# Recurrent gate products as three rounded products, in a two-part float32 network on one core

**Profiler page.** The page is one execution under the profiler, slowest core; times in us unless marked ns, Lnnn a source line. Parts: engine busy times, 40 slices in busy tenths (PEclk is TensorE's granted clock), DMA queues, the critical chain, the costliest instruction groups (busy, mean ns, idle before and its releaser), DMA issues.

```text
span 3347.6 us, 43698 instructions
## 1 busy us (share of the span) xinstructions
PE 3330.7 (99%) x17468; PEld 2854.1 (85%) x17468; DVE 2083.1 (62%) x2848; ACT 1609.0 (48%) x2160; POOL 173.5 (5%) x241
## 2 busy tenths in 40 slices
PE   8999999999999999999999999999999999999999
PEld 7899888899889888899988888888888877788887
DVE  5567555656767655656667655665655666657564
ACT  5543444445543444434555454454445454454543
POOL 2000000000000000000000000000000321200000
PEclk9999999999999999999999999999999999999999
DMA  8665666565555566565566555555655555565555
GB/s 267 209 196 167 199 182 181 188 185 170 180 181 177 186 185 182 176 202 171 176 194 223 174 192 181 162 168 182 183 187 180 168 170 163 170 209 190 170 183 170
DMA packets 314331, 617.59 MB, mean 184 GB/s; under 512 B 20940, under 2 KB 22804, under 8 KB 313744
## 3 DMA queue, kind: packets, MB, share of 16 engines
q1 hardware_dynamic: 301520, 581.05, 55.5%
q0 software_dynamic: 10336, 27.45, 2.6%
q10 hardware_dynamic: 2272, 6.30, 0.5%
HBM read 608.10 MB, written 6.62 MB: 184 GB/s over the span
## 4 chain that ended last, share of the span: by engine, by line
PE 96%; DVE 2%; ACT 1%; issue 0%; POOL 0%; DMA 0%; SPq 0%; DVEq 0%; ACTq 0%
PE acc L1503 29%; PE acc L1505 29%; PE acc L1504 29%; PE tr L1556 2%; PE tr L1607 2%; PE nm L1643 1%; DVE work L1088 1%; DVE weights_lo L1084 1%; PE sc L1623 1%; PE tr L1632 0%; PE sc L1615 0%; ACT work L868 0%; ACT weights_hi L857 0%; PE nm L1623 0%; PE nm L1598 0%
## 5 line engine op out<-in xcount | busy, mean ns | idle before, releaser
L1084 DVE TENSOR_TENSOR weights_lo<-weights_raw,weights_hi 128x1024 fp32r<-128x1024 f32 x1104 | 1345.2, 1229 | 1026.2 <-ACT weights_hi L857 1021.9
L857 ACT ACTIVATE weights_hi<-weights_raw 128x1024 fp32r<-128x1024 f32 x1104 | 1163.2, 1059 | 1246.2 <-PE acc L1505 1151.0
L1503 PE MATMUL acc<-weights_hi,u_hi 128*128 128x512 f32 x2368 | 941.7, 398 | 2.0 <-DVE weights_lo L1084 1.9
L1505 PE MATMUL acc<-weights_hi,u_lo 128*128 128x512 f32 x2368 | 923.9, 390 | 0.0
L1504 PE MATMUL acc<-weights_lo,u_hi 128*128 128x512 f32 x2368 | 922.7, 390 | 0.0
L1503 PEld LDWEIGHTS acc<-weights_hi,u_hi 128*128 128x128 f32 x2368 | 444.9, 188 | 98.9 <-issue 9.0
L1505 PEld LDWEIGHTS acc<-weights_hi,u_lo 128*128 128x128 f32 x2368 | 444.5, 188 | 94.1
L1504 PEld LDWEIGHTS acc<-weights_lo,u_hi 128*128 128x128 f32 x2368 | 445.1, 188 | 88.5
L1503 PE MATMUL acc<-weights_hi,y_hi 128*128 128x512 f32 x1280 | 504.7, 394 | 3.8 <-DVE y_lo L1088 2.5
L1505 PE MATMUL acc<-weights_hi,y_lo 128*128 128x512 f32 x1280 | 499.2, 390 | 0.0
L1504 PE MATMUL acc<-weights_lo,y_hi 128*128 128x512 f32 x1280 | 499.0, 390 | 0.0
(11 more groups left out here) (252 smaller groups left out, 1966.4 us busy)
## 6 DMA issues: line engine op xcount, KB each, us to landing
weights_raw<-in_w_in_dram SPq DMA_DIRECT2D x384, 512.0 KB, 3.9
weights_raw<-in_w_out_dram SPq DMA_DIRECT2D x256, 512.0 KB, 4.1
weights_raw<-in_a_w_in_dram SPq DMA_DIRECT2D x176, 512.0 KB, 3.8
weights_raw<-in_b_w_in_dram SPq DMA_DIRECT2D x112, 512.0 KB, 3.8
weights_raw<-in_c_w_in_dram SPq DMA_DIRECT2D x112, 512.0 KB, 3.9
weights_raw<-in_w_mem_kv_dram SPq DMA_DIRECT2D x64, 512.0 KB, 4.5
kv_scratch<-work ACTq DMA_DIRECT2D x8, 512.0 KB, 4.6
qk_tiles<-in_w_a_dram POOLq DMA_DIRECT2D x8, 512.0 KB, 4.5
```

Of the source, the lines that this page charges most:

```text
L857: SC_E.activation(WH[:, b % RING], RAW[:, b % RING], ACT.Copy).then_inc(sem("hi_done"), 1)
L1084: V.tensor_tensor(WL[:, b % RING], RAW[:, b % RING], WH[:, b % RING].bitcast(F32), ALU.subtract).then_inc(sem("lo_done"), 1)
L1503: T.matmul(dst, hi_l, hi_r, start=start, stop=False, **kw)
L1505: return T.matmul(dst, lo_l, hi_r, start=False, stop=stop, **kw)
```

**Old kernel.**

| | before |
|---|---|
| time, median of 3 runs | 3349.76 us (3349.72 to 3349.78) |
| the profiled execution | 3349.36 us, span 3347.6 us |
| PE busy | 3330.7 us, 99% |
| DVE busy | 2083.1 us, 62% |
| ACT busy | 1609.0 us, 48% |
| POOL busy | 173.5 us, 5% |
| granted TensorE clock | 9 tenths or more in all 40 slices |

**Task.**

```python
def rg_lru(x, w_a, b_a, w_x, b_x, lam):
    xh = x.reshape(b_, s_, H_B, DB)                       # H_B = 8, DB = 256
    r = jax.nn.sigmoid(jnp.einsum("bshi,hij->bshj", xh, w_a)... + b_a)
    i = jax.nn.sigmoid(jnp.einsum("bshi,hij->bshj", xh, w_x)... + b_x)
    log_a = -LRU_C * r * jax.nn.softplus(-lam)
    a = jnp.exp(log_a)
    u = x * i * jnp.sqrt(-jnp.expm1(2.0 * log_a))
    ...                                                   # h_t = a_t * h_(t-1) + u_t
    return h

def hybrid_layer(x, ...):
    u = rms_norm(x, norm_g)
    p = u @ w_in
    qk, v, o, z_a, ig, fg, xb, z_b = jnp.split(p, SPLIT_AT, axis=-1)
    ...
    xc = causal_dwconv(xb, lru_conv_w) + lru_conv_b
    y_b = rg_lru(xc, w_a, b_a, w_x, b_x, lam) * jax.nn.silu(z_b)
    return x + jnp.concatenate([y_a, y_b], axis=-1) @ w_out
```

**Change tried.** Each gate product, before eight float32 matmuls, is formed of rounded parts: high x high, high x low and low x high, 24 matmuls. ScalarE rounds the two weight tiles of a quarter (`WXH`, piece `wax`) and GpSimd takes their remainder in place of the loaded tile (`WXL`). ScalarE rounds the convolved input (`CVH`, piece `cvs`) and VectorE takes its remainder (`CVL`); both lie where `ZT` and `ZB` come later. For the second to fourth quarters the weights are loaded five slots earlier in the plan, now ahead of the quarter's input chunk, and the gate products and the pieces of the recurrence move one slot later; `lrz` and `lry` stay in their slots. In the first quarter the offset of the pieces stays at three.

```diff
@@ lru_in, after the input chunk and the two convolution pieces
             c = pl.here() + 1
             if p == 0:
                 c += 3
+            else:
+                c += 1
+            for w in range(2):
+                pl.piece(pl.here() + (2 if p == 0 else -3) + w, "wax", w=w)
+            pl.piece(c + 2 if p == 0 else c + 1, "cvs")
             for w in range(2):
                 pl.piece(c + 3 + w, "lgate", l=l, p=p, w=w)
             pl.piece(c + 5, "lru", l=l, p=p)
@@ 
         for p in range(4):
             if p:
-                pl.piece(pl.here() + 4, "load_wax", l=l, p=p)
+                pl.piece(pl.here() - 1, "load_wax", l=l, p=p)
                 lru_in(p)
             lru_gate(p)
@@ buffers
+        with nc.sbuf_tensor("qk_rounded", [P, 4096], F32R) as QKR:
+            with nc.sbuf_tensor("work_rounded", [P, 13824], F32R) as WR:
+                pass
...
+        WXH, WXL = view(QKR, 0, 2, 4, 256), view(QKR, 2048, 2, 4, 256)
+        CVH, CVL = view(WR, 12560, 4, 256), view(WR, 8464, 4, 256)
@@ gpsimd
+                    elif k == "wax":
+                        wait(pool, "wx_hi", p)
+                        G.tensor_tensor(WXL[:, p.w], WAX[:, p.w], WXH[:, p.w].bitcast(F32), ALU.subtract
+                                        ).then_inc(sem("wx_lo"), 1)
                     elif k == "load_fg":
-                        wait(pool, "ms_pe", p.last["ms"])
+                        wait(pool, "lw_pe", p.last["lgate"])
@@ scalar
+                    elif k == "wax":
+                        act.wait_ge(sem("wax_in"), 32 * (p.n // 2 + 1))
+                        wait(act, "ms_pe", last["ms"])
+                        wait(act, "lw_pe", last.get("lgate"))
+                        SC_E.activation(WXH[:, p.w], WAX[:, p.w], ACT.Copy).then_inc(sem("wx_hi"), 1)
+                    elif k == "cvs":
+                        wait(act, "cx_c", last["cx"])
+                        wait(act, "yb_lo", last.get("lry"))
+                        if p.n == 0:
+                            act.wait_ge(sem("tb_st"), 16)
+                        SC_E.activation(CVH, CV, ACT.Copy).then_inc(sem("cv_hi"), 1)
                     elif k == "lrz":
                         wait(act, "zb_out", last["zb"])
-                        if p.n == 0:
-                            act.wait_ge(sem("tb_st"), 16)
+                        wait(act, "lw_pe", last["lgate"])
@@ vector
                     elif k == "zb":
                         dve.wait_ge(sem("mm_done"), done(p))
+                        wait(dve, "lw_pe", last["lgate"])
...
+                    elif k == "cvs":
+                        wait(dve, "cv_hi", p)
+                        V.tensor_tensor(CVL, CV, CVH.bitcast(F32), ALU.subtract).then_inc(sem("cv_lo"), 1)
@@ tensor
                     elif k == "lgate":
-                        wait(pe, "cx_c", last["cx"])
-                        pe.wait_ge(sem("wax_in"), 32 * (p.n // 2 + 1))
+                        wait(pe, "cv_lo", last["cvs"])
+                        wait(pe, "wx_lo", p)
                         for f in range(4):
                             h, jt = f // 2, f % 2
                             for it in range(2):
-                                m = T.matmul(TR[:, h, 256 * jt:256 * jt + 256], WAX[:, p.w, 2 * h + it, jt * P:jt * P + P],
-                                             CV[:, 2 * h + it], start=it == 0, stop=it == 1)
+                                i, js = 2 * h + it, slice(jt * P, jt * P + P)
+                                m = split3(TR[:, h, 256 * jt:256 * jt + 256], WXH[:, p.w, i, js], WXL[:, p.w, i, js],
+                                           CVH[:, i], CVL[:, i], it == 0, it == 1)
                         m.then_inc(sem("lw_pe"), 1)
```

**Forecast.** The prediction took TensorE, busy for 99% of the span, as the bound. 9.1 us gained on gate products less some 6.5 us of waits gave -2.6 us: 3347.2 us, 8 times in 10 between 3340 and 3355.

**Effect.** Run time went up by 0.72%.

The changed kernel takes 3373.6 us (median of 5 runs, 3370.24 to 3378.1), against 3349.72 us in the same session: 23.9 us more, a ratio of 1.0072 with a 95% interval of 1.0058 to 1.0086. The profiled execution is the slowest of the five, 3378.1 us with a span of 3376.3 us.

The account below looks back on a forecast made before the run.

Parts of the forecast that it names:

- The gain on the gate products: Sixteen gate products on TensorE: 24 rounded matmuls take 2.88 us instead of 3.45, giving back 0.57 us each, 9.1 in all.
- The move by one block: Three of four quarters per layer: lru pieces come later, losing one block of respite between scan and lrz; some 6.5 us.
- six places: Between scan and lrz in three of four quarters of each layer: 1 to 2 us of new TensorE waits each.
- GpSimd's part: Subtraction for the gate weights' low parts: estimated at 1.9 us for 1024 columns, loaded and done well ahead.
- The route to the slower side: Convolved input's low part comes late: gate products wait 1 us more, lru stages 3 us each; 3375 us, chance 0.13.

**Why the prediction was wrong.**

The forecast was 3347.2 us, 2.6 us faster, within 3340 to 3355. The kernel takes 3373.6 us, 23.9 us slower than before.

The main cause is that GpSimd's subtraction, by which the low parts of the gate weights are formed, stops VectorE while it runs. With that subtraction cut from 1024 columns to 8 (the low part of the gate weights is left out), and every matmul, copy and wait kept, the kernel took 3348.9 us, 24.7 us less. With the subtraction alone put into the kernel before, that one took 3371.8 us, 22.1 us more. With the same subtractions done by VectorE, it took 3354.4 us, 19.2 us less. In the trace, three weights_lo of VectorE (the low parts of the streamed weights) take 7.16 us while two subtractions of GpSimd run, and 3.49 us in the kernel before; the longest single one is 3.43 us, where the usual one is 1.23 us. VectorE makes the low parts that TensorE's next blocks need, so its delay is TensorE's wait.

Point by point:

- **The gain on the gate products** was put at 0.57 us each, 9.1 us in all. It is there. In the kernel with the 8 columns the second gate product of a quarter starts 5.7 us after the first, where it was 6.32 us (1636.20 to 1642.52) before: 0.62 us for each of the 16, 9.9 us.
- **The move by one block** was expected to cost 1 to 2 us of TensorE waits in each of six places, with the rounding of the gate weights inside that figure. That makes 6 to 12 us; the forecast's sum took some 6.5 us, its low end. Alone the move cost 4.4 us (3354.03 against 3349.67 us). The kernel with the 8 columns has the move, the copies and the whole gain, and is 0.75 us under the kernel before; 4.4 and 9.9 taken out, 4.8 us are left for the copies and the low part of the input, 3.2 us of them gate products that wait for that part, 0.8 us four times. So move, copies and the low part of the input cost 9.2 us and not 6.5; this alone would have left the time within the range.
- **The step that failed** was GpSimd's part, which the forecast dismissed as "loaded and done well ahead". The forecast asked when the result is needed, and it was ready in time indeed: nothing waits for it. It put at nothing what the instruction does to its neighbour while it runs, and that was worth 24.7 us. The estimate of GpSimd's own time was low as well, 1.9 us from two smaller shapes against 2.8 us measured on average and 2.40 us at the shortest.
- **The route to the slower side** was named, with 3375 us: the low part of the convolved input comes after the late low parts of the weights, and gate products and the stages of the recurrence wait. Waits of these two kinds were found, but what sets them off, the hold by GpSimd, was not seen, and the side had a chance of 0.13. That 3375 us lies so near 3373.6 us is luck. It had 16 us for all sixteen gate products, and 7.1 us were measured, at four of them; it had 18 us for six stages of the recurrence, and waits for weights_lo grew by 15.6 us, the longest of them (2.44 us) in the first quarters, right behind GpSimd's work and ahead of the gate products; and it had no term for the lower clock.

How the time comes together, from the profiles of the changed kernel and of the one with 8 columns: waits for weights_lo 18.6 against 5.9 us, waits of gate products 7.1 against 3.2 us, together 16.6 us; and four stretches at half clock of some 1.5 us each, 6 us. That is 22.6 of the 24.7 us between the medians. The two profiled executions are further apart, 29.0 us (3378.1 against 3349.1 us). Set side by side matmul for matmul, the changed kernel's falls behind by 0.5 us from 129 to 594 us and by 2.6 us from 1757 us on, where the two kernels do the same work; at that rate, 0.15%, it is some 5 us over the whole. This execution alone shows a granted clock of 0.95 outside the four stretches too (the other four have a mean of 0.997 or 0.998 over the whole), and 0.15% is too little to show in a stretch of 50 us (418 matmuls against 419 in the kernel before, from 1000 to 1050 us). Why it ran so is open. So is why the changed kernel's times spread over 8 us, where those of the other kernels stay within 2 us: of the four, the two with 0.998 took 3370.2 and 3370.6 us, the two with 0.997 took 3373.6 and 3375.9 us, which goes with one or two more stretches at half clock, but their waits are not known.

The Trainium skill, page "SBUF — State Buffer", section "Who interferes with whom", states that a VectorE instruction with two SBUF inputs contends with a GpSimd instruction that reads SBUF, and that whichever comes second is blocked until the first is done. This case's traces agree: 3.67 us were lost by three such VectorE instructions beside 5.84 us of GpSimd's, and instructions of the two ended in turn (803.17 GpSimd, 804.24 VectorE, 806.51 GpSimd, 807.59 VectorE). The same section says it of VectorE's two-port modes as well; that four TENSOR_SCALAR with one input tile in SBUF took 5.61 us beside GpSimd, and 1.38 us without it, fits that, though no run here shows in which mode they ran. ScalarE was not held: its copy of the same tile size that ran from 611.84 us, beside GpSimd's subtraction, took 1.06 us, and the mean of such copies was 1059 ns before and after.

**What to carry to other kernels.**

An idle GpSimd is no free place for elementwise work on SBUF when VectorE is what the critical path leans on: here a pair of subtractions took 3.67 us from VectorE to save it 2.4 us, and the same subtractions by VectorE itself made the kernel 19.2 us faster (3354.4 against 3373.6 us). When work goes to an engine off the critical path, ask two questions and not one: when its result is needed, and whom it stops while it runs. And where TensorE's lead over its suppliers is used up, one more delay is a wait at once, and a longer one can be paid twice, as a wait and then as a stretch at the lower clock. A move of the gate products and the recurrence by one block cost 4.4 us by itself, without any stretch at the lower clock.

**What the runs showed of the hardware.**

- GpSimd's hold on VectorE was larger than VectorE's own time for the work: 2.8 us for a 128x1024 float32 subtraction on GpSimd against 1.22 us on VectorE. The Trainium skill, page "GPSIMD Engine Reference", section "Elementwise — side-by-side cycle accounting", has a two-input add of 2048 columns 1.96 times slower on GpSimd; the shortest here, 2.40 us, is 1.97 times VectorE's 1.22 us, which agrees.
- TensorE's clock can fall to half behind a short wait. In the kernel before, with GpSimd's subtractions alone added, four gate products waited about 2.3 us each; around three of them the granted clock of a 12 us stretch was 0.86, with 3.4 us at 1.2 GHz, and around the fourth it stayed at 1.00 (2.4 GHz). In the changed kernel matmuls of 256 columns started 0.21 us apart for 3.4 us behind a wait of 1.78 us, and 0.12 us apart again after that. Not every such wait did it: one of 2.44 us and one of 1.76 us in the changed kernel left the clock as it was. In the kernel with VectorE doing the subtraction the waits at and before the gate products were 1.2 us at most, and the clock stayed whole. The Trainium skill, page "TensorE: Matmul & The Clock Gate", section "What's actually happening", says that "the default state is throttled, and activity releases the throttle"; that the clock fell only behind waits of TensorE agrees with it.
- A wait labelled "issue" can be a wait for an engine: TensorE's 7.1 us ended each time with VectorE's low part of the input, 0.1 us after it at 821.10 us.
